# Prompt depthwise convolution as column-tiled matmuls on replicated, shifted inputs

## The chip, the cores and the metric

One Trainium2 chip, eight cores, one program on all of them. Each core works on one prompt sequence (2048 tokens) and on 16 sample sequences of 4 tokens, with its own copy of the weights in HBM, and no core waits for another. The time of a run is that of the slowest core, in device microseconds (us). Of the engines of a core this document speaks of PE (TensorE), ACT (ScalarE), DVE (VectorE), POOL (GpSimd) and SP (SyncE, which here does nothing but issue DMAs).

## What is computed

One layer of a hybrid decoder, width 1024. The part that the change touches is the causal depthwise convolution of the second branch, width 31, over the channels of `u`:

```
h = rmsnorm(x, g_pre);  proj = h @ w_in
q, k, v, z_a, r, glu_in, z_b, g_a, g_b = split(proj)
branch A: gated linear attention over q, k, v with decay from r -> y_a
branch B: glu_a, glu_g = split(glu_in); u = glu_a * sigmoid(glu_g)
          c[t] = b + sum over i in 0..30 of w_dw[i] * u[t - 30 + i]      (each of 1024 channels by itself)
          y_b = (silu(layernorm(c)) * silu(z_b)) @ w_b_out
x = x + (sigmoid(g_a) * y_a + sigmoid(g_b) * y_b) @ w_o
x = x + sigmoid(x @ w_pg) * (p @ w_pe);  y = rmsnorm(x, g_final)
```

The states after the last token of both branches are outputs too.

## The kernel before

The prompt is worked in four tiles of 512 tokens, and then the 64 sample tokens in a fifth (`run_tile`, called five times). The weights come as 25 slabs of 1 MB in bf16 (`wslab` in float32 from HBM in the first tile, cast by the DMA and written back as bf16 to `wbf`; from `wbf` in the later tiles). Three slab buffers rotate. `get_slab` hands out the next slab and issues the loads up to two ahead; a load waits on its queue until PE has read the slab that was in the buffer (`issue_slabs`). In the first tile POOL issues the load, and SP issues the write to `wbf`, which waits for that load; in later tiles SP issues the load.

The convolution runs on PE. For each of eight groups of 128 channels (`conv_filler(c)`) there are 31 matmuls, one for each tap: the weights are a 128x128 diagonal matrix of that tap's coefficients, the moving operand is `u2T[:, c, tap:tap+512]` (channels on partitions, tokens along the row), and all 31 add up in one PSUM bank (L492). The 31 diagonal matrices of a group are one slab of 992 KB, `wdg[c]`, and take their turn in the rotation between slab 9 and slab 10. DVE builds them once, in the first tile (`mk_build`, L823, four pieces for each group, called between the groups of matmuls of the projections by `pending_builds`), in two staging tiles that are also `x1T` and `ogT`, and SP writes each finished group to HBM. A staging tile is reused when its write has landed.

Eight GLU groups (`glu_filler`, L472 and L477, which make `u2T`) and the eight convolution groups are "fillers": `fill(n)` puts them between the steps of the attention loop over four blocks of 128 tokens, one after the scores of a block (L528), three after its outputs (L539, L540, L544). So GLU groups lie in the first two blocks, and convolution groups 0 to 7 in the last two. Two matmuls with ones (L502, L503) gather the layer norm's sums for each group. The projection z_b (L364), with the slabs 10 and 11, follows.

Order on a queue is program order. A `dma` waits through `_waits` for the last writer and the readers of what it writes, and for the last writer of what it reads, and takes its semaphore from the buffer that it is given:

```
    def dma(self, q, out, in_, reads, writes, holder):
        self._waits(q, reads, writes)
...
        q.h.dma_start(out=out, in_=in_).then_inc(holder.sem, 16)
        holder.cnt += 16
        self._mark((holder.sem, holder.cnt), reads, writes)
```

Of the kernel before, what the change touches and what calls it, by code (L numbers as in the profile page):

```python
# [148 lines left out]
def build_program():  # L149
# [13 lines left out]
    cstb_d = dti("cstb", [128, 2048])  # L163
    vec_d = dti("vec", [128, 2048 + 288])
# [7 lines left out]
    wbf = nc.dram_tensor("wbf", [NSLAB_W, 128, SLAB_E], BF16, kind="Internal").ap()  # L172

    with ExitStack() as es:
# [10 lines left out]
        cstb = sbt(es, [128, 2048], BF16)  # L185
        vec = sbt(es, [128, 2048 + 288], F32)
# [6 lines left out]
        junk = sbt(es, [128, 1024], BF16)  # L193
# [37 lines left out]
        wdwT = vec.t[:, 2080:2080 + 248]  # L231
        CB = [cst.b[0], cstb.b[0], vec.b[0]]
# [17 lines left out]
        def tile_slab_list(diagb, first=False):  # L250
            l = []
            if not first:
                for i in range(10):
                    l.append((wbf[i], SLAB_E, castb[i], -1))
                for c in range(8):
                    l.append((wdg[c], DG_E, diagb[c], -1))
# [5 lines left out]
            for c in range(8):  # L262
                l.append((wdg[c], DG_E, diagb[c], -1))
            for i in range(10, 25):
                l.append((wslab[i], SLAB_E, None, i))
            return l
# [67 lines left out]
        def run_tile(es_t, B, T, TS, NS, sample, xsrc, psrc, ydst, tok0, last, xt, next_pro):  # L334
# [147 lines left out]

            def conv_filler(c):
# [255 lines left out]
            for j in range(NS):  # L739
                kb.op(act, lambda h, j=j: h.activation(out=junk.t[0:TS, :], in_=xt.t[0:TS, j, :], func=AF.Square, accum_out=smallv(4)[0:TS, j:j + 1]), [xt.b[j]], [junk.b[0], ss2])  # L740
# [5 lines left out]
        def alloc_bufs(es_t, T, TS, NS, sample):  # L746
# [39 lines left out]
            B["x1T"] = mk([128, 8, T], BF16, 1)  # L786
# [25 lines left out]
        with ExitStack() as es_p:  # L812
# [79 lines left out]
def _bf_exact_consts():  # L892
    cst = np.zeros((128, 768), np.float32)
    cstb = np.zeros((128, 2048), np.float32)
# [19 lines left out]
    cstb[:, 1024:2048] = np.tile(cm.reshape(1, 1024), (128, 1))  # L914
    return cst, cstb
# [64 lines left out]
```

How the kernel before makes its waits and increments, by code:

```python
    def _waits(self, eng, reads, writes):  # L63
        deps = {}
        def add(d):
            if d is None:
                return
            s, v = d
            k = id(s)
            if k not in deps or deps[k][1] < v:
                deps[k] = (s, v)
        for b in reads:
            add(b.w)
        for b in writes:
            add(b.w)
            for d in b.r.values():
                add(d)
        for k, (s, v) in deps.items():
            if eng is self.pe and s is self.pe.sem:
                continue
            if eng.seen.get(k, 0) >= v:
                continue
            eng.h.wait_ge(s, v)
            eng.seen[k] = v
# [10 lines left out]
    def op(self, eng, fn, reads=(), writes=()):  # L97
        self._waits(eng, reads, writes)
        ins = fn(eng.h)
        eng.cnt += 1
        ins.then_inc(eng.sem, 1)
        self._mark((eng.sem, eng.cnt), reads, writes)
# [23 lines left out]
    def barrier(self):  # L126
        for e in self.engs:
            for o in self.engs:
                if o is e or o.cnt == 0:
                    continue
                k = id(o.sem)
                if e.seen.get(k, 0) < o.cnt:
                    e.h.wait_ge(o.sem, o.cnt)
                    e.seen[k] = o.cnt
            for hld in self.dma_holders:
                k = id(hld.sem)
                if e.seen.get(k, 0) < hld.cnt:
                    e.h.wait_ge(hld.sem, hld.cnt)
                    e.seen[k] = hld.cnt
```

## Time and profile before

| | us |
|---|---|
| median of 3 runs (lowest, highest) | 1419.61 (1418.04, 1428.67) |
| the profiled execution | 1423.74 |
| its span, slowest core (core 2) | 1422.2 |
| spans of the eight cores | 1398.5 to 1422.2 |
| PE busy, matmuls | 1167.5 (82%) |
| DVE busy | 500.8 (35%) |
| ACT busy | 445.1 (31%) |
| POOL busy | 106.3 (7%) |

Stretches of the slowest core: the first prompt tile ends near 373 us, the second near 654 us, and the fourth near 1212 us; the sample tile takes the rest. Busy time of PE counts matmuls, which are pipelined; the time between the starts of two matmuls is shorter than the mean that a row gives for one. "Landing" is the time from the issue of a DMA on its queue to the moment when its data is there and its semaphore is full.

### The profile page before, as it was taken

What the parts mean: (1) busy time and instruction counts of PE and PEld (TensorE: products, weight loads), DVE (VectorE), ACT (ScalarE), POOL (GpSimd) and SP (SyncE); (2) the same over time, 40 slices, a digit from 0 to 9 for tenths busy, and PEclk for the clock granted to TensorE, in tenths of its full rate; (3) what the DMA queues carried; (4) which work ended last, traced back from release to release, by engine and by line L of the source; (5) the groups of instructions that cost most, each with busy time, mean ns of one, the idle gap of its engine ahead of it and who ended that gap; (6) DMA issues with size and microseconds to landing.
All of it is one profiled execution on the core that took longest, in us unless ns stands there. A gap on an engine that the chain in (4) does not pass through costs nothing.

```text
span 1422.2 us, 18344 instructions; the slowest of 8 cores (1398.5 to 1422.2 us)
## 1 busy us (share of the span) xinstructions
PE 1167.5 (82%) x6329; PEld 572.6 (40%) x6329; DVE 500.8 (35%) x821; ACT 445.1 (31%) x868; POOL 106.3 (7%) x172
## 2 busy tenths in 40 slices
PE   0887899775999999879999999899999995545545
PEld 0433344332454444334454443444444442234432
DVE  4473213353423114645131256432312454102134
ACT  0412334212524235125242431362334312231210
POOL 1000000000000000001000000010000000401211
PEclk9989999998999999999999999999999997665556
DMA  9989639999554334425443553263434431998996
GB/s 207 263 231 239 189 121 198 213 215 220 193 186 143 136 132 148 130 92 206 165 146 115 149 194 127 90 200 119 144 130 144 155 120 59 231 227 278 339 285 247
DMA packets 48410, 253.43 MB, mean 178 GB/s; under 512 B 4801, under 2 KB 13010, under 8 KB 28960
## 3 DMA queue, kind: packets, MB, share of 16 engines
q1 hardware_dynamic: 25200, 181.43, 36.7%
q0 software_dynamic: 23120, 70.83, 24.0%
q8 instruction: 53, 0.87, 0.2%
q14 instruction: 37, 0.30, 0.1%
HBM read 231.92 MB, written 53.99 MB: 201 GB/s over the span
## 4 chain that ended last, share of the span: by engine, by line
PE 60%; DMA 26%; DVE 5%; issue 4%; ACT 3%; POOL 1%; another core or an unknown queue 0%; DVEq 0%; ACTq 0%; POOLq 0%; SPq 0%
PE ps L492 15%; PE ps L374 11%; PE ps L364 8%; DMA t<-wslab 7%; PE ps L643 6%; DMA wbf<-t 5%; DMA gss<-t 5%; DMA t<-sgla 3%; PE ps L477 3%; PE ps L472 3%; PE ps L685 3%; PE ps L662 3%; DMA wdg<-t 2%; PE ps L424 1%; DMA css<-t 1%
## 5 line engine op out<-in xcount | busy, mean ns | idle before, releaser
L374 PE MATMUL ps<-t 128*128 128x512 bf16 (+1 forms) x952 | 236.3, 401 | 20.0 <-DVE t L689 8.4
L492 PE MATMUL ps<-t 128*128 128x512 bf16 x992 | 221.4, 381 | 3.8 <-DMA t<-wdg 2.9
L364 PE MATMUL ps<-t 128*128 128x512 bf16 (+1 forms) x800 | 147.6, 347 | 17.5 <-DMA t<-wbf 12.9
L374 PEld LDWEIGHTS ps<-t 128*128 128x128 bf16 (+1 forms) x952 | 96.2, 103 | 150.5 <-issue 59.4
L492 PEld LDWEIGHTS ps<-t 128*128 128x128 bf16 x992 | 96.0, 97 | 120.7 <-issue 7.2
L643 PE MATMUL ps<-t 128*128 128x512 bf16 (+1 forms) x640 | 126.4, 359 | 20.7 <-ACT t L644 8.8
L364 PEld LDWEIGHTS ps<-t 128*128 128x128 bf16 x800 | 69.8, 102 | 94.9 <-issue 19.7
L643 PEld LDWEIGHTS ps<-t 128*128 128x128 bf16 x640 | 57.3, 105 | 81.9 <-issue 28.1
L494 ACT ACTIVATE t<-ps,t 128x512 bf16<-128x512 f32 (+1 forms) x40 | 24.5, 613 | 206.4 <-PE ps L492 171.4
L595 DVE SCALAR_TENSOR_TENSOR t<-pst,t 128x512 bf16<-128x512 bf16 (+1 forms) x34 | 23.4, 729 | 185.5 <-PE pst L593 155.5
L644 ACT ACTIVATE t<-ps 128x512 bf16<-128x512 f32 (+1 forms) x80 | 41.6, 521 | 133.3 <-PE ps L643 82.4
L472 PE MATMUL ps<-t 128*128 128x512 bf16 (+1 forms) x320 | 66.8, 356 | 12.2 <-DMA t<-wslab 10.8
L685 PE MATMUL ps<-t 128*128 128x512 bf16 (+1 forms) x320 | 61.5, 355 | 11.8 <-DMA t<-wslab 5.7
L477 PE MATMUL ps<-t 128*128 128x512 bf16 (+1 forms) x320 | 65.4, 351 | 2.6 <-ACT t L583 2.6
L662 PE MATMUL ps<-t 128*128 128x512 bf16 (+1 forms) x320 | 60.2, 351 | 6.9 <-DMA t<-wslab 4.9
L568 DVE SCALAR_TENSOR_TENSOR t<-t,ps 128x256 f32<-128x256 f32 x64 | 30.7, 480 | 65.2 <-DMA gss<-t 59.8
L588 DVE SCALAR_TENSOR_TENSOR t<-t,ps 128x256 f32<-128x256 f32 x64 | 30.7, 480 | 62.4 <-PE ps L544 56.2
L823 DVE SCALAR_TENSOR_TENSOR t<-t 128x1024 bf16<-128x1024 bf16 (+1 forms) x32 | 37.9, 1188 | 32.0 <-DMA wdg<-t 30.0
L324 ACT ACTIVATE t<-pst 128x1024 bf16<-128x1024 bf16 (+1 forms) x17 | 17.0, 999 | 101.7 <-PE pst L322 101.7
L460 DVE SCALAR_TENSOR_TENSOR t<-t,ps 128x512 bf16<-128x512 bf16 x32 | 21.6, 686 | 74.7 <-ACT t L474 37.4
L729 ACT ACTIVATE t<-ps 128x512 f32<-128x512 f32 (+1 forms) x34 | 20.3, 597 | 84.1 <-PE ps L374 77.6
L685 PEld LDWEIGHTS ps<-t 128*128 128x128 bf16 x320 | 28.6, 104 | 44.4 <-issue 15.8
(137 smaller groups left out, 1350.4 us busy)
## 6 DMA issues: line engine op xcount, KB each, us to landing
t<-wbf SPq DMA_DIRECT2D x100, 1024.0 KB, 4.9
t<-wdg SPq DMA_DIRECT2D x40, 992.0 KB, 4.8
t<-wslab POOLq DMA_DIRECT2D x25, 1024.0 KB, 15.9
wbf<-t SPq DMA_DIRECT2D x25, 1024.0 KB, 13.6
t<-x_p POOLq DMA_DIRECT2D x4, 2048.0 KB, 13.9
y_p<-t POOLq DMA_DIRECT2D x16, 512.0 KB, 8.1
t<-sgla POOLq DMA_DIRECT2D x16, 512.0 KB, 18.0
gss<-t POOLq DMA_DIRECT2D x16, 512.0 KB, 12.1
```

What stands on the lines that cost most here:

```text
L364: kb.mm([lambda h, kc=kc, i=i, P=P: h.matmul(P.t[:, 0:T], lhsT=slab.t[:, kc * 512 + lhs_off + i * 128: kc * 512 + lhs_off + (i + 1) * 128] ...
L374: kb.mm([lambda h, kc=kc, P=P: h.matmul(P.t[0:TS, 0:512], lhsT=lhs.t[:, kc, col(j)], rhs=slab.t[:, kc * 512:(kc + 1) * 512], start=(kc == ...
L472: kb.mm([lambda h, kc=kc, P=P: h.matmul(P.t[:, 0:T], lhsT=slg.t[:, kc * 512 + ii * 128: kc * 512 + (ii + 1) * 128], rhs=hT.t[:, kc, :], st ...
L477: kb.mm([lambda h, kc=kc, P=P: h.matmul(P.t[:, 0:T], lhsT=sla.t[:, kc * 512 + (2 + ii) * 128: kc * 512 + (3 + ii) * 128], rhs=hT.t[:, kc, ...
L492: fns = [lambda h, tap=tap, P=P, dg=dg, c=c: h.matmul(P.t[:, 0:T], lhsT=dg.t[:, tap * 128:(tap + 1) * 128], rhs=u2T.t[:, c, tap:tap + T], ...
L568: kb.op(dve, lambda h, hd=hd: h.scalar_tensor_tensor(out=so.t[:, hd, :], in0=S0f[r_].t[:, hd, :], scalar=Eb.t[:, hd, 48 + sq_:49 + sq_], i ...
L588: kb.op(dve, lambda h, hd=hd: h.scalar_tensor_tensor(out=S.t[:, hd, :], in0=S.t[:, hd, :], scalar=Eb.t[:, hd, j * TS + TS - 1:j * TS + TS] ...
L643: kb.mm([lambda h, kc=kc, P=P: h.matmul(P.t[:, 0:T], lhsT=slab_.t[:, kc * 512 + i * 128: kc * 512 + (i + 1) * 128], rhs=hT.t[:, kc, :], st ...
L644: kb.op(act, lambda h, P=P: h.activation(out=dst.t[:, di, :], in_=P.t[:, 0:T], func=AF.Tanh, scale=0.5), P.b, [dst.b[di]])
L662: kb.mm([lambda h, kc=kc, i=i, Pa=Pa: h.matmul(Pa.t[:, 0:T], lhsT=sa.t[:, kc * 512 + i * 128: kc * 512 + (i + 1) * 128], rhs=ogT.t[:, kc, ...
L685: kb.mm([lambda h, kc=kc, i=i, Pb=Pb: h.matmul(Pb.t[:, 0:T], lhsT=sbb.t[:, kc * 512 + i * 128: kc * 512 + (i + 1) * 128], rhs=zbT.t[:, kc, ...
L823: kb.op(dve, lambda h: h.scalar_tensor_tensor(out=stg.rearrange("p (t k) -> p t k", k=128)[:, t0:t1, :], in0=ident_b.unsqueeze(1).broadcas ...
```

## The change

For the prompt tiles the 31 matmuls with diagonal weights become 32 matmuls with 128x32 weights. A group of 128 channels is taken as four sets of 32 channels (g). A tile `U4` holds, for each set, the 32 channels four times, one below the other on the partitions, each copy shifted by one token more (`i_` = 0 to 3). One matmul then handles four taps of 32 channels: its weights are four 32x32 diagonal blocks, its output goes to 32 partitions of PSUM, and `tile_position=(0, 32 * g)` places it in the columns of the array that belong to them. Eight steps q, of four taps each, cover the 31 taps and an empty one.

The shifted copies are made by DMA: `rep_dma(c)` issues 16 DMAs from SBUF to SBUF on SP, each of 32 partitions x 540 bf16 (34 KB). `U4` has two buffers; the copies for group c+1 are issued ahead of the matmuls of group c. The packed weights of eight groups are two slabs of 1 MB (`wdp`), in place of eight diagonal slabs; DVE builds them in the first tile ahead of the diagonal ones, which the sample tile still uses. To make room, `x1T` now lies on the first half of `A2`, `junk` is smaller, the sum of squares of the final norm writes to `on`, and the staging tiles of the builds are `ogT` (packed groups and even diagonal groups) and `U4` (odd ones).

```diff
+            def rep_dma(c):
+                U4 = B["U4"]
+                for g in range(4):
+                    for i_ in range(4):
+                        kb.dma(sp, U4.t[32 * i_:32 * (i_ + 1), c % 2, g, 0:540], u2T.t[32 * g:32 * (g + 1), c, i_:i_ + 540], [u2T.b[c]], [U4.b[c % 2]], U4.b[c % 2])
+
             def conv_filler(c):
...
-                dg = get_slab()
+                if sample:
+                    dg = get_slab()
+                else:
+                    if c % 4 == 0:
+                        cst_["pw"] = get_slab()
+                    dg = cst_["pw"]
+                    U4 = B["U4"]
+                    if c == 0:
+                        rep_dma(0)
+                    if c + 1 < 8:
+                        rep_dma(c + 1)
...
-                    fns = [lambda h, tap=tap, P=P, dg=dg, c=c: h.matmul(P.t[:, 0:T], lhsT=dg.t[:, tap * 128:(tap + 1) * 128], rhs=u2T.t[:, c, tap:tap + T], start=(tap == 0), stop=(tap == 30)) for tap in range(31)]
-                kb.mm(fns, dg.b + [u2T.b[c]], P.b)
+                    fns = [lambda h, g=g, q=q, P=P, dg=dg, c=c: h.matmul(P.t[32 * g:32 * (g + 1), 0:T], lhsT=dg.t[:, (c % 4) * 1024 + g * 256 + q * 32:(c % 4) * 1024 + g * 256 + (q + 1) * 32],
+                                                                           rhs=U4.t[:, c % 2, g, 4 * q:4 * q + T], start=(q == 0), stop=(q == 7), tile_position=(0, 32 * g))
+                           for q in range(8) for g in range(4)]
+                kb.mm(fns, dg.b + ([u2T.b[c]] if sample else [B["U4"].b[c % 2]]), P.b)
...
-                kb.op(act, lambda h, j=j: h.activation(out=junk.t[0:TS, :], in_=xt.t[0:TS, j, :], func=AF.Square, accum_out=smallv(4)[0:TS, j:j + 1]), [xt.b[j]], [junk.b[0], ss2])
+                kb.op(act, lambda h, j=j: h.activation(out=on.t[0:TS, :], in_=xt.t[0:TS, j, :], func=AF.Square, accum_out=smallv(4)[0:TS, j:j + 1]), [xt.b[j]], on.b + [ss2])
...
+            def mk_pack(c):
+                def f():
+                    stg_t = B["ogT"]
+                    stg = stg_t.t.rearrange("p a b -> p (a b)")
+                    kb.op(dve, lambda h: h.scalar_tensor_tensor(out=stg[:, (c % 4) * 1024:(c % 4 + 1) * 1024].rearrange("p (a b) -> p a b", b=32),
...
+                    if c % 4 == 3:
+                        kb.dma(sp, wdp[c // 4], stg, stg_t.b, [packb[c // 4]], packb[c // 4])
+                return f
+            for c in range(8):
+                pending_builds.append(mk_pack(c))
```

How this moves the instructions, at three places. First, SP in the second prompt tile, from the load of the last GLU slab on. `wbf`, `wdg` and `wdp` are the weights in HBM, `t` are tiles in SBUF, and s1_pe, s3_dve and the like are the semaphores that an instruction waits for. Before:

```order
L122 DMA t<-wbf 128x4096 [waits s37_d_t6_0_sp,s1_pe]
L122 DMA t<-wdg 128x3968 [waits s35_d_t7_0_sp,s1_pe]
L122 DMA t<-wdg 128x3968 [waits s36_d_t8_0_sp,s1_pe]
L122 DMA t<-wdg 128x3968 [waits s37_d_t6_0_sp,s1_pe]
L122 DMA t<-wdg 128x3968 [waits s35_d_t7_0_sp,s1_pe]
L122 DMA t<-wdg 128x3968 [waits s36_d_t8_0_sp,s1_pe]
```

Now (s40_d_t21_0_sp and s41_d_t21_1_sp are the semaphores that the copies into the two buffers of `U4` themselves raise):

```order
L122 DMA t<-wdp 128x4096 [waits s37_d_t7_0_sp,s1_pe]
L122 DMA t<-wdp 128x4096 [waits s38_d_t8_0_sp,s1_pe]
L122 DMA t<-wbf 128x4096 [waits s39_d_cast10_sp,s57_d_t6_0_sp,s1_pe]
L122 DMA t<-t 32x540 [waits s3_dve,s40_d_t21_0_sp]
L122 DMA t<-t 32x540 [waits s40_d_t21_0_sp] x15
L122 DMA t<-t 32x540 [waits s3_dve,s41_d_t21_1_sp]
L122 DMA t<-t 32x540 [waits s41_d_t21_1_sp] x15
L122 DMA t<-t 32x540 [waits s3_dve,s40_d_t21_0_sp,s1_pe]
L122 DMA t<-t 32x540 [waits s40_d_t21_0_sp] x15
```

The 128 copies of a tile stand behind the load of the first z_b slab, and the load of the second z_b slab stands behind 80 of them; every copy waits for the semaphore of the copy before it.

Second, PE at two convolution groups in a row, groups 2 and 3 of the first tile. Before:

```order
L492 MATMUL ps<-t 128x512 x31
L502 MATMUL ps<-t 128x512
L503 MATMUL ps<-t 128x512
L492 MATMUL ps<-t 128x512 x31
L502 MATMUL ps<-t 128x512
L503 MATMUL ps<-t 128x512
```

Now:

```order
L519 MATMUL ps<-t 32x512 [waits s40_d_t21_0_sp]
L519 MATMUL ps<-t 32x512 x31
L531 MATMUL ps<-t 128x512
L532 MATMUL ps<-t 128x512 [waits s2_act]
L519 MATMUL ps<-t 32x512 [waits s41_d_t21_1_sp]
L519 MATMUL ps<-t 32x512 x31
```

Each group now starts with a wait for its copies.

Third, DVE in the first tile, from the first build to the product with the decay that PE's next matmuls wait for (L426 before, L437 now). Before:

```order
L823 SCALAR_TENSOR_TENSOR t<-t 128x1024 [waits s20_d_diag0_sp]
L823 SCALAR_TENSOR_TENSOR t<-t 128x1024 [waits s3_dve] x2
L823 SCALAR_TENSOR_TENSOR t<-t 128x896 [waits s3_dve]
L823 SCALAR_TENSOR_TENSOR t<-t 128x1024 [waits s21_d_diag1_sp]
L823 SCALAR_TENSOR_TENSOR t<-t 128x1024 [waits s3_dve] x2
L823 SCALAR_TENSOR_TENSOR t<-t 128x896 [waits s3_dve]
L426 TENSOR_TENSOR t<-ps,t 128x512 [waits s1_pe,s2_act] x4
```

Now:

```order
L869 SCALAR_TENSOR_TENSOR t<-t 128x1024 [waits s3_dve,s20_d_pack0_sp]
L869 SCALAR_TENSOR_TENSOR t<-t 128x1024 [waits s3_dve] x3
L858 SCALAR_TENSOR_TENSOR t<-t 128x1024 [waits s3_dve,s21_d_pack1_sp]
L858 SCALAR_TENSOR_TENSOR t<-t 128x1024 [waits s3_dve] x2
L858 SCALAR_TENSOR_TENSOR t<-t 128x896 [waits s3_dve]
L858 SCALAR_TENSOR_TENSOR t<-t 128x1024
L858 SCALAR_TENSOR_TENSOR t<-t 128x1024 [waits s3_dve] x2
L858 SCALAR_TENSOR_TENSOR t<-t 128x896 [waits s3_dve]
L437 TENSOR_TENSOR t<-ps,t 128x512 [waits s1_pe,s2_act] x4
```

The packed groups share one staging tile, so that the second four wait for the first write to land, and the first diagonal group for the second write.

## Rows read from the trace of the kernel before

**Rows 1.** The page: engines' busy time, PE, granted clock and DMA in 40 slices.

```profile
PE 1167.5 (82%) x6329; PEld 572.6 (40%) x6329; DVE 500.8 (35%) x821; ACT 445.1 (31%) x868; POOL 106.3 (7%) x172
PE   0887899775999999879999999899999995545545
PEclk9989999998999999999999999999999997665556
DMA  9989639999554334425443553263434431998996
```

**Rows 2.** The page: chain that ended last, and the costliest group of the convolution (busy us, mean ns).

```profile
PE ps L492 15%; PE ps L374 11%; PE ps L364 8%; DMA t<-wslab 7%; PE ps L643 6%; DMA wbf<-t 5%; DMA gss<-t 5%; DMA t<-sgla 3%; PE ps L477 3%; PE ps L472 3%; PE ps L685 3%; PE ps L662 3%; DMA wdg<-t 2%; PE ps L424 1%; DMA css<-t 1%
...
L492 PE MATMUL ps<-t 128*128 128x512 bf16 x992 | 221.4, 381 | 3.8 <-DMA t<-wdg 2.9
```

**Rows 3.** Busy time by stretch: convolution stages of the second and first tile (window, length, engines, clock, DMA).

```profile
463.25:529.37 66.12, 62.10 (x320) 29.23 (x318) 8.60 (x16) 20.31 (x50) 2.40 (x4) 1.00 0.38 129
156.16:227.31 71.15, 64.12 (x321) 29.81 (x320) 8.62 (x16) 20.31 (x50) 4.07 (x7) 0.98 0.50 141
```

**Rows 4.** Timeline of PE, second tile's convolution (start, length, engine, line, count, idle before).

```profile
480.33 6.87 PE L492 MATMUL ps<-t 128*128 128x512 bf16 x31
487.03 0.38 PE L502 MATMUL ps<-t 128*128 128x512 bf16 x1
487.25 0.38 PE L503 MATMUL ps<-t 128*128 128x512 bf16 x1
487.46 6.87 PE L492 MATMUL ps<-t 128*128 128x512 bf16 x31
...
520.22 6.87 PE L492 MATMUL ps<-t 128*128 128x512 bf16 x31
```

**Rows 5.** Waits of SP's queue in the second tile's convolution stage (us, times, longest).

```profile
SPq L85 <- PE ps L492: 60.1, 8, 8.5
SPq L85 <- PE ps L477: 6.5, 1, 6.5
```

**Rows 6.** Timeline of SP: the first two DMAs, then one write and one load alone.

```profile
1.07 0.39 SPq L122 DMA_DIRECT2D t<-cst  x1
1.52 0.42 SPq L122 DMA_DIRECT2D t<-vec  x1
...
90.40 0.32 SPq L122 DMA_DIRECT2D wdg<-t  x1
...
447.51 0.32 SPq L122 DMA_DIRECT2D t<-wdg  x1
```

**Rows 7.** DMAs, 90.3 to 94.3 us: engines' busy share in 40 slices of 0.1 us, and issue.

```profile
DMA  0000000009909709709509509509509700000099
...
wdg<-t SPq DMA_DIRECT2D x1, 992.0 KB, 3.8
```

**Rows 8.** DMAs, 447.4 to 452.4 us: the same, in slices of 0.125 us.

```profile
DMA  0000000099442910979949499994949741000000
...
t<-wdg SPq DMA_DIRECT2D x1, 992.0 KB, 4.6
```

**Rows 9.** DMA issues of the whole run: KB each, median us from issue to landing.

```profile
t<-wbf SPq DMA_DIRECT2D x100, 1024.0 KB, 4.9
...
wdg<-t SPq DMA_DIRECT2D x8, 992.0 KB, 16.2
...
t<-cst SPq DMA_DIRECT2D x1, 384.0 KB, 3.4
```

**Rows 10.** Timeline of PE: the same matmuls at half clock and at full clock.

```profile
39.56 3.57 PE L396 MATMUL ps<-t 128*16 128x512 bf16 x8 [1.43 <-ACT t L324]
43.06 4.68 PE L374 MATMUL ps<-t 128*128 128x512 bf16 x16
...
136.82 3.57 PE L472 MATMUL ps<-t 128*128 128x512 bf16 x8 [4.97 <-DMA t<-wslab]
...
324.37 3.62 PE L374 MATMUL ps<-t 128*128 128x512 bf16 x16
...
373.30 1.89 PE L396 MATMUL ps<-t 128*16 128x512 bf16 x8
```

**Rows 11.** DMA issue of POOL's slab load at 210.2 us (us to landing).

```profile
DMA to landing us min/median/max: 9.3/9.3/9.3
```

**Rows 12.** Timeline of DVE in the first tile, where builds wait for staging writes.

```profile
63.07 5.08 DVE L823 SCALAR_TENSOR_TENSOR t<-t 128x1024 bf16<-128x1024 bf16 x4 [13.73 <-DMA wdg<-t]
...
76.65 2.48 DVE L426 TENSOR_TENSOR t<-ps,t 128x512 bf16<-128x512 f32 x4
...
115.76 0.69 DVE L531 TENSOR_TENSOR t<-ps,t 128x512 bf16<-128x512 f32 x1
```

More of the change, by code:

```diff
@@ L248, in build_program, with conv_slabs, tile_slab_list @@
         castb = [Buf(f"cast{i}") for i in range(NSLAB_W)]
-        def tile_slab_list(diagb, first=False):
+        packb = [Buf("pack0"), Buf("pack1")]
+        def conv_slabs(l, smp):
+            if smp:
+                for c in range(8):
+                    l.append((wdg[c], DG_E, diagb[c], -1))
+            else:
+                for k_ in range(2):
+                    l.append((wdp[k_], SLAB_E, packb[k_], -1))
+        def tile_slab_list(diagb, first=False, smp=False):
             l = []
@@ L254, in tile_slab_list @@
                     l.append((wbf[i], SLAB_E, castb[i], -1))
-                for c in range(8):
-                    l.append((wdg[c], DG_E, diagb[c], -1))
+                conv_slabs(l, smp)
                 for i in range(10, 25):
@@ L261, in tile_slab_list @@
                 l.append((wslab[i], SLAB_E, None, i))
-            for c in range(8):
-                l.append((wdg[c], DG_E, diagb[c], -1))
+            conv_slabs(l, smp)
             for i in range(10, 25):
@@ L293, in build_program @@
         for t_ in range(5):
-            slab_seq.extend(tile_slab_list(diagb, first=(t_ == 0)))
+            slab_seq.extend(tile_slab_list(diagb, first=(t_ == 0), smp=(t_ == 4)))
         def smallv(i, n=4):
@@ L486, in conv_filler @@
                 Pm, Pq = cst_["Pm"], cst_["Pq"]
-                dg = get_slab()
+                if sample:
+                    dg = get_slab()
+                else:
+                    if c % 4 == 0:
[6 more added lines that the diff above has]
+                        rep_dma(c + 1)
                 P = acq()
@@ L785, in alloc_bufs @@
             B["xt"] = [xt_s] if sample else [mk([128, NS, D], F32, NS) for _ in range(2)]
-            B["x1T"] = mk([128, 8, T], BF16, 1)
+            B["x1T"] = TB(B["A2"].t[:, 0:8, :], B["A2"].b[0:8]) if not sample else mk([128, 8, T], BF16, 1)
+            if not sample:
+                B["U4"] = mk([128, 2, 4, 544], BF16, 2)
             B["sgs"] = [mk([128, T], BF16) for _ in range(2)]
@@ L819, in f @@
                 def f():
-                    stg_t = (B["x1T"] if c % 2 == 0 else B["ogT"])
-                    stg = stg_t.t.rearrange("p a b -> p (a b)")[:, 0:DG_E]
+                    if c % 2 == 0:
+                        stg_t = B["ogT"]
+                        stg = stg_t.t.rearrange("p a b -> p (a b)")[:, 0:DG_E]
+                    else:
+                        stg_t = B["U4"]
+                        stg = stg_t.t.rearrange("p a b c -> p (a b c)")[:, 0:DG_E]
                     t0, t1 = piece * 8, min(31, piece * 8 + 8)
@@ L893, in _bf_exact_consts @@
     cst = np.zeros((128, 768), np.float32)
-    cstb = np.zeros((128, 2048), np.float32)
+    cstb = np.zeros((128, 2080), np.float32)
     idx = np.arange(128)
@@ L914, in _bf_exact_consts @@
     cstb[:, 1024:2048] = np.tile(cm.reshape(1, 1024), (128, 1))
+    cstb[:, 2048:2080] = (np.arange(128)[:, None] % 32 == np.arange(32)[None, :]).astype(np.float32)
     return cst, cstb
@@ L947 @@
     cst, cstb = _bf_exact_consts()
-    vec = np.zeros((128, 2048 + 288), np.float32)
+    vec = np.zeros((128, 2048 + 288 + 256), np.float32)
     vec[:, 0:1024] = f(g_pre)[0][None, :]
@@ L955 @@
     vec[:, 2080:2080 + 248] = f(w_dw)[0].reshape(31, 8, 128).transpose(2, 1, 0).reshape(128, 248)
+    wpad = np.zeros((32, 1024), np.float32)
+    wpad[0:31] = f(w_dw)[0]
+    vec[:, 2336:2336 + 256] = wpad.reshape(8, 4, 8, 4, 32).transpose(1, 4, 2, 3, 0).reshape(128, 256)
     if _NC is None:
```

18 lines of the change are left out of this document (13 added, 5 removed).

## The prediction

> **What bounds the kernel now.** I read the page first. PE is busy 82% of the span and is nearly full in every slice of the prompt tiles, at a granted clock of 0.9 to 1.0; DVE, ACT and POOL are at 35%, 31% and 7% [rows 1]. In the chain of waits PE's lines lead, and the largest single one is the convolution, L492, with 15%; its 992 matmuls keep PE busy for 221.4 us, and only 2.9 us of idle time before them is put down to its diagonal slabs [rows 2]. So less PE work in the convolution is worth time, as long as nothing else takes its place.
>
> Then the stretch itself. In the second tile the convolution stage, from the end of the last GLU matmul to the start of the z_b projection, takes 66.1 us, with PE busy for 62.1 of them at full clock, and the DMA engines 38%; in the first tile it takes 71.15 us [rows 3]. One group of 31 matmuls starts 6.70 us before the next matmul (480.33 to 487.03), which is 0.216 us for one of them; groups start 7.1 to 8.2 us apart [rows 4]. The reader is to see that PE waits for nothing there. The queue that waits is SP: through practically the whole stage it stands behind PE's reads of a slab (60.1 and 6.5 us, the latter begun before the stage) [rows 5]. It has one load to issue for each group, and no hurry. The change gives just this queue new work.
>
> **What it removes.** Per prompt tile, 8 x 31 x 0.216 = 53.6 us of PE's 66.1, and six of eight slab loads of the convolution. The loads were hidden behind PE, so they give nothing, apart from the wait for the first diagonal slab in the first tile, which lies within the 71.15.
>
> **What it adds on PE.** 32 matmuls a group in eight steps of four column tiles. No row shows column tiles, so their cost lies between four at once (eight passes of 512 columns) and one after another (32 passes). At half clock eight passes take 3.57 us [rows 10], so a group costs 3.6 us or 14.3. I take 3.6, since the four write to different partitions and use different columns; both ends matter little, as will be seen. The Trainium skill, "TensorE: Matmul & The Clock Gate", Part 3, has three column tiles of 512 columns measured at 2.38 times the speed of one after another. By it a group would take about a third of 14.3, and the sum below would move by some 5 us.
>
> **What it adds on SP.** This decides. `rep_dma` gives each of its 16 copies the same buffer to write and the same semaphore. `_waits` adds a wait for the last writer of the buffer, and for the second to sixteenth copy that is the copy before. The order of SP's instructions shows it: fifteen copies in a row, each waiting for the semaphore that the one before raises. So a group does not cost 16 issues, but 16 round trips from issue to landing, one after the other, and a tile 128 of them, on one queue. Nothing can overlap them: the two buffers of U4 change nothing, since the copies of group c+1 stand behind those of group c.
>
> The length R of a trip has no row of its own. Three rows bound it. The write of 992 KB at 90.40 us, which reads SBUF as the copies do, has its first packets at 91.2 and its last at about 93.5 [rows 6, 7], and lands 3.8 us after the issue. So 3.8 - 2.3 = 1.5 us of it is not transfer. Each of the 16 engines moved 62 KB in those 2.3 us, 27 KB per us, so the two rows of 1080 bytes that a copy gives each engine take 0.1 us. From the end of one issue to the next on SP is 0.06 us (1.46 to 1.52) [rows 6]. Together R = 1.66, say **1.7 us**. From below: the load at 447.51, with packets from 448.3 to 451.6 and 4.6 us to landing, leaves 1.3 us outside its packets [rows 6, 8], hence R = 1.45. From above: the load of `cst` lands after 3.4 us [rows 9], of which its 24 KB for each engine explain 0.9, hence R = 2.5 + 0.16, about 2.65. I take the write, as it has the same source, the same queue and no other traffic beside it.
>
> The Trainium skill, "DMA: Bandwidth & Descriptors", section "Anatomy of one DMA", puts a fixed cost of about 2.0 us on a DMA of any size (fitted for GpSimd's path) and warns that transfers under 64 KB are mostly overhead. By it R would be 2.1 and the time about 2313 us. It speaks against this change, and so do the rows, with a somewhat shorter trip.
>
> **The sum for tiles 2 to 4.** After the last GLU matmul SP issues the first z_b load (0.4 us), then the copies. The stage becomes:
> - 0.4 for that issue, and 0.4 for the second z_b load, which stands behind 80 copies. PE needs it only after the stage, and it no longer waits for anything.
> - 128 x 1.7 = 217.6 for the copies.
> - 2 x 2.8 = 5.6, since the copy behind each of the two loads has to wait in the same queue until 1 MB is through: 4.9 us from its issue [rows 9], less 0.4 and 1.7.
> - 3.6 for the last group's matmuls. Those of groups 0 to 6, the attention steps, the transposes and the sums lie beside copies (27 us a group) and cost nothing. Were that cover gone, they would cost PE's own 12 us and more.
> - 3.5 from the last group to z_b: 2.3 now (527.1 to 529.4 [rows 3, 4]), and more as PE will be at half clock after waits of 20 us and more.
> - 2.8 for the return of the clock: after an idle stretch eight matmuls took 3.57 us, not 1.89, and the next 16 took 4.68, not 3.62 [rows 10].
>
> That is 233.9 against 66.1, or +167.8 us a tile and +503.4 for three.
>
> **The first tile.** Here POOL loads the z_b slab in float32 when the last GLU slab is free, SP's write of it to `wbf` waits for the landing, and all copies stand behind that write: 9.3 us [rows 11] and 0.4. Then 217.6; 3.4 for copies behind two writes (a lone one lands in 3.8 [rows 7], less 0.4 and 1.7, twice); 0.4; 3.6; 3.5; 2.8. That is 241.0 against 71.15, +169.9.
>
> Ahead of it, DVE. Eight more builds of about 1.2 us, and the first ones reuse one staging tile: the second four wait for the first write as the third diagonal group does now (13.73 us, until 63.07), then the first diagonal group waits for the second write. L426 comes at 76.65 now [rows 12]; with packs until 68.1, a write of some 11 us (an estimate between the lone 3.8 [rows 7] and the usual 16.2 [rows 9]) and two diagonal groups of 5 each it comes at 89 to 90, 13 us later, and PE's next matmuls wait for it. Later builds wait in turn, so L531 (115.76 now) can be late by up to 35 if writes take the usual 16.2 us [rows 9, 12]; with PE late, fewer loads compete with them. I take +15, between 0 (all of it hidden) and +35.
>
> The sample tile keeps its matmuls, loads and sizes: 0. So do the other edits (`x1T` on the half of A2 that z_b no longer needs when it is written, the sum of squares into `on`, a wider constant): each waits only for what is long done.
>
> **Sum:** 503.4 + 169.9 + 15 = +688 us, from 512 trips mainly; in general the change is 512 R - 182. On the profiled execution, 1423.7, it gives 2112; that one was 4 us above the median, so I predict **2108 us**.
>
> **Rivals.**
> - **The chain of trips, R from 1.4 to 2.3: 0.80.** 2108 at 1.7; the ends give 1954 and 2415. For it: the waits in SP's order, the landings. This is the forecast.
> - **Longer trips, above 2.3: 0.10.** If a small copy behaves as the `cst` load, R is 2.65 and the time 2594. Against: that load was the first on its queue, with others beside it.
> - **Shorter trips, under 1.4: 0.06.** The fixed parts of rows 7 and 8 overlap for a copy within SBUF; at R = 1.0 the time is 1750. Against: the first packet alone comes 0.8 us after the issue.
> - **Issue bound, and faster: 0.02.** If a wait on the copy ahead costs nothing, as when its semaphore is full at once, SP pays only its 0.32 us an issue [rows 6]. The sum is zero at R = 182/512 = 0.356 us, and below that the saved matmuls win: at 0.32 it is -18, so 1401 us. Against: no landing in the trace comes near 0.36.
> - **The array does not take four tiles at once.** The convolution then is not shorter on PE, the change doesn't do what it says, but only the last group of a tile shows it: 4 x 10.7 = +43, 2151 us, inside the forecast's range. I give it one chance in four. With copies that cost nothing it would decide the sign; with this chain it can't.
> - Anything else: 0.02, half of it near no change.
>
> **Range and chances.** R dominates: 51 us for each 0.1. From 1.45 (1980) down by what a shorter prologue saves (15) gives 1965; on the other side R = 2.2 gives 2364, and tiles in a row or a longer prologue 2400. 1965 to 2400 leaves out the two outer cases and the edges, about 2 in 10. About 1% is what a measurement of this kernel can tell from no change. Slower by more: 0.97; within it: 0.01; faster by more: 0.02.
>
> **What the profile after would show.** The convolution stage of a prompt tile is 215 to 250 us long, with SP's copies filling it, each issued 0.05 us after the landing of the one ahead; the median landing of the `t<-t` copies is 1.6 us. PE waits in L519 for the copies, about 24 us a group, with the granted clock at half there. Concurrent tiles show as a group of 32 matmuls within 4 us at half clock. In the first tile the first group starts some 10 us later behind the slab load, and L437 near 90 us. The prediction is wrong if the copies are issued 0.3 us apart, if their landing is outside 1.4 to 2.3 us, if SP is through long before PE, or if the stages explain less than nine tenths of the difference.

## The result, and the profile after

The changed kernel takes 2173.3 us (median of ten runs; lowest 2170.1), the kernel before, run beside it, 1421.0: 1.530 times as long (95% interval 1.526 to 1.534). Some runs of a kernel are some per cent longer, with the cores of one die at a lower granted clock; the ratios and comparisons here leave such runs out. The profiled execution has a span of 2168.5 us on its slowest core, against 1422.2. Here is its page, the lines that answer to [rows 1] and [rows 2]; in the costliest group the idle time before the matmuls stands after the bar, with what ended most of it:

```profile
PE 1077.0 (50%) x6361; PEld 520.5 (24%) x6361; DVE 510.7 (24%) x829; ACT 445.5 (21%) x868; POOL 106.5 (5%) x172
PE   3654111188794111197991121598931112993554
PEclk9877555598997555599995555799975555996655
DMA  9694011089652001143540010334420011428997
...
L519 PE MATMUL ps<-t 128*32 128x512 bf16 x1024 | 114.0, 624 | 822.8 <-DMA t<-t 822.8
```

The convolution's matmuls cost 114.0 us in place of 221.4, and PE is busy for 90 us less. But it now waits 822.8 us for `t<-t`, the shifted copies. The four valleys in PE's slices are the four convolution stages. In them the granted clock is 0.5, half speed, and the DMA engines are almost idle too: a busy share of 0 to 2 tenths. Nobody works; everyone waits for one thing after another. Its trips:

```profile
L122 SPq DMA_DIRECT2D t<-t x512: 507/507/592, 194.7 to 1831.6; - x171
L122 SPq DMA_DIRECT2D t<-wbf x100: 319/320/548, 574.8 to 2144.5; - x100
...
SPq L85 <- DMA t<-t: 656.2, 480, 5.8
```

The first two rows are SP's issues by what they move: count, then min/median/max in ns of the issue itself. The last is from the waits of SP's queue: it stood 656.2 us, 480 times, behind one of its own copies. That is 15 waits for each of 32 groups. The copies' median landing is 1.80 us.

The stretches that answer to [rows 3], second and first tile (same columns; the clock is the 0.56):

```profile
673.50:919.55 246.05, 38.85 (x330) 16.49 (x329) 8.62 (x16) 20.31 (x50) 2.40 (x4) 0.56 0.10 28
184.50:441.47 256.97, 39.71 (x329) 15.78 (x328) 8.61 (x16) 20.39 (x50) 4.25 (x7) 0.56 0.13 34
```

And PE in the first of them, which answers to [rows 4]: a group is 3.60 us of work behind 22.68 us of waiting, the first one behind 32.87.

```profile
707.21 3.60 PE L519 MATMUL ps<-t 128*32 128x512 bf16 x32 [32.87 <-DMA t<-t]
...
735.99 3.60 PE L519 MATMUL ps<-t 128*32 128x512 bf16 x32 [22.68 <-DMA t<-t]
```

**Where the 746 us went.** From the last GLU matmul to the start of z_b the four tiles grew by 185.8, 179.7, 181.7 and 182.9 us, 730.1 together. The last GLU matmul of the first tile starts 28.4 us later (155.9 to 184.3). All the rest is 12 us shorter, nearly all of it in the sample tile (209.4 to 198.1). Those two figures compare the slowest core of one run with that of another. From the start of the fourth tile's z_b to the end, the eight cores of the kernel before take 322.5 to 337.5 us and those of the changed one 314.9 to 332.2, with medians of 329.1 and 327.6, so most of the 11 us is the spread between cores. 730.1 + 28.4 - 12.2 = 746.3.

### The profile page after: what moved, and what is told of

It is laid out like the page before. It is cut to its first block, busy times and chain, and to the rows that moved or that the text cites. A ratio compares the mean times of both kernels' runs of the same rounds, so it can differ in the third digit from the quotient of the medians.

```text
span 2168.5 us, 19483 instructions; the slowest of 8 cores (2135.0 to 2168.5 us)
## 1 busy us (share of the span) xinstructions
PE 1077.0 (50%) x6361; PEld 520.5 (24%) x6361; DVE 510.7 (24%) x829; ACT 445.5 (21%) x868; POOL 106.5 (5%) x172
## 4 chain that ended last, share of the span: by engine, by line
DMA 58%; PE 31%; issue 4%; DVE 3%; SPq 1%; ACT 1%; POOL 1%; DVEq 0%; another core or an unknown queue 0%; ACTq 0%; POOLq 0%
DMA t<-t 42%; PE ps L385 7%; PE ps L375 5%; DMA t<-wslab 5%; PE ps L672 4%; DMA gss<-t 3%; PE ps L483 3%; PE ps L488 3%; DMA t<-sgla 2%; DMA wbf<-t 2%; PE ps L714 2%; PE ps L691 2%; DMA wdg<-t 2%; DMA wdp<-t 1%; DVE t L858 1%
## 5 line engine op out<-in xcount | busy, mean ns | idle before, releaser
L519 PE MATMUL ps<-t 128*32 128x512 bf16 x1024 | 114.0, 624 | 822.8 <-DMA t<-t 822.8
L519 PEld LDWEIGHTS ps<-t 128*32 128x32 bf16 x1024 | 40.3, 138 | 882.9 <-issue 882.9
L375 PEld LDWEIGHTS ps<-t 128*128 128x128 bf16 x800 | 70.4, 102 | 93.4 <-issue 19.1
L672 PEld LDWEIGHTS ps<-t 128*128 128x128 bf16 x640 | 57.4, 105 | 76.4 <-issue 22.2
L612 ACT ACTIVATE t<-ps,t 128x256 bf16<-128x256 f32 (+1 forms) x68 | 32.2, 474 | 33.1 <-POOL t L610 28.4
```

The lines of the kernel that those rows point to most:

```text
L375: kb.mm([lambda h, kc=kc, i=i, P=P: h.matmul(P.t[:, 0:T], lhsT=slab.t[:, kc * 512 + lhs_off + i * 128: kc * 512 + lhs_off + (i + 1) * 128] ...
L519: fns = [lambda h, g=g, q=q, P=P, dg=dg, c=c: h.matmul(P.t[32 * g:32 * (g + 1), 0:T], lhsT=dg.t[:, (c % 4) * 1024 + g * 256 + q * 32:(c % ...
L612: kb.op(act, lambda h, hd=hd: h.activation(out=on.t[0:TS, hd * 256:(hd + 1) * 256], in_=oview(hd), func=AF.Copy, scale=smallv(3)[0:TS, hd: ...
L672: kb.mm([lambda h, kc=kc, P=P: h.matmul(P.t[:, 0:T], lhsT=slab_.t[:, kc * 512 + i * 128: kc * 512 + (i + 1) * 128], rhs=hT.t[:, kc, :], st ...
```

## The experiments

The theory after the result: the time is the chain of one copy's landing and the next one's issue. The rivals are that the copies cost what they are (their number, their bytes, SP's 0.51 us for each), and that column tiles don't run at once. All ratios are to the kernel before, run beside each of three sets of experiments (e1 to e4; e5 to e8; e9 to e11), each set on another chip; it took 1424.7, 1426.4 and 1419.0 us there, so across sets the ratios compare better than the times. "Stage" is the time from the start of the last GLU matmul to z_b on the slowest core, given for the four tiles in order; it is 71.4, 66.5, 66.5 and 67.4 us before, and 257.1, 246.3, 248.2 and 250.3 in the changed kernel.

### One wait for a group (e1)

```diff
-                        kb.dma(sp, U4.t[...], u2T.t[...], [u2T.b[c]], [U4.b[c % 2]], U4.b[c % 2])
+                kb.dma_n(sp, [(U4.t[...], u2T.t[...]) for g in range(4) for i_ in range(4)], [u2T.b[c]], [U4.b[c % 2]], U4.b[c % 2])
```

`dma_n` waits once, issues all 16 copies on one semaphore, and marks the buffer once with the full count.

> The same 512 copies in the same order on SP, but the 16 copies of a group are issued behind one wait (for the group's input and for the buffer) and the matmuls wait for the full count of all 16. Theory (the loss is the chain of waits, one round trip of 1.86 us for each copy): SP now pays its issue alone, 0.51 us a copy by the changed kernel's trace, so 65 us a tile in place of 239; convolution stage of tiles 2 to 4 about 77 us, time about 1490 us (1450 to 1530), so still slower than before, by 4 to 8%. Rival (small copies within SBUF are slow by themselves, in the DMA engines, whoever waits for them): the stage stays above 200 us and the time above 2000. Second rival (matmuls in 32 columns, or PE's low clock, cost the time): stage far above 77 us with SP idle in it.

Measured: 1564.9 us (1562.7 to 1570.7), ratio 1.098 (1.092 to 1.104); stages 109.4, 90.6, 91.3 and 93.5. The same 512 copies, without the waits between them, save 608 of the 752 us. The chain is shown. The size was missed by 75 us, though: in a row the copies are issued some 0.62 us apart, not 0.51, which makes 10 us a group and explains 56 of the 75 (512 x 0.11).

```profile
L135 SPq DMA_DIRECT2D t<-t x512: 507/575/1712, 196.3 to 1217.3; - x171
...
560.90 3.60 PE L530 MATMUL ps<-t 128*32 128x512 bf16 x32 [4.71 <-DMA t<-t]
570.89 3.61 PE L530 MATMUL ps<-t 128*32 128x512 bf16 x32 [5.42 <-DMA t<-t]
```

The issue itself grows to a median of 575 ns, and PE's groups now start 10 us apart, mostly still behind the copies. That the bound has moved from the trips to SP's issuing is what e8 puts to the test.

### Half of the copies (e2)

```diff
-                for g in range(4):
+                for g in range(2):
```

> The changed kernel with its chain, but only the copies of channel sets 0 and 1 (8 of 16 a group); the other half of U4 keeps old content, so the prompt's convolution is left half undone. Everything on PE is the same. Theory: 64 trips less a tile, 4 x 64 x 1.86 = 476 us less, about 1697 us. If the time were in PE (column tiles, half clock) or in a fixed cost of each group, less than a quarter of that would go.

Measured: 1701.1 us (one run); stages 138.1, 127.7, 128.6 and 130.3. The time goes with the number of trips: 256 fewer take 472 us off, 1.84 for each, which is also what the spacing of the copies shows (1.86).

### No copies (e3)

```diff
             def rep_dma(c):
-                U4 = B["U4"]
-                for g in range(4):
...
+                return
```

> The changed kernel without any copy: the matmuls read U4 as it stands (set to 0.5 at the start), so the prompt's convolution is left out in effect, while PE, ACT and the slab loads do the same. It prices the packed matmuls alone. Theory: four column tiles work at once, so a group of 32 takes about 1.9 us at full clock, a stage of tiles 2 to 4 is 28 to 30 us in place of 66.5, and the time is about 1300 us (1280 to 1320): 4 x 37 less, 28 more ahead of the first tile's attention for the builds. Rival (tiles one after another): 6.9 us a group and about 1450 us.

Measured: 1347.3 us (1344.0 to 1352.1), ratio 0.945 (0.941 to 0.950). This is what the matmuls would give without any copy, and it gains less than I expected: the stages are 41.5 to 43.2 us, not 28 to 30. PE's timeline of the second tile shows both halves of it.

```profile
462.57 1.91 PE L516 MATMUL ps<-t 128*32 128x512 bf16 x32
...
469.81 0.59 PE L528 MATMUL ps<-t 128*128 128x512 bf16 x1 [5.33 <-ACT t L520]
470.19 0.63 PE L529 MATMUL ps<-t 128*128 128x512 bf16 x1
470.75 3.60 PE L516 MATMUL ps<-t 128*32 128x512 bf16 x32
...
490.13 0.59 PE L528 MATMUL ps<-t 128*128 128x512 bf16 x1 [5.37 <-ACT t L520]
```

First, 32 matmuls in 1.91 us at full clock: four column tiles run at once, since eight matmuls take 1.89 [rows 10]. The rival "one after another" falls. Second, PE gets ahead of others. The layer norm's sums (L528) wait 5.3 us, twice a tile, for ACT's copy of the convolution's result, and ACT does that in order, behind its part in the norm of the attention output, which waits for POOL:

```profile
465.98 2.17 ACT L609 ACTIVATE t<-ps,t 128x256 bf16<-128x256 f32 x4 [1.66 <-POOL t L607]
...
468.99 0.68 ACT L520 ACTIVATE t<-ps,t 128x512 bf16<-128x512 f32 x1
```

After each such wait the next group runs at half clock, 3.60 us. The granted clock over the stage is 0.84.

```profile
458.00:499.70 41.70, 28.59 (x331) 12.08 (x329) 8.63 (x16) 20.09 (x50) 2.40 (x4) 0.84 0.18 58
```

### One wait, and the diagonal builds later (e4)

```diff
-            for c in range(8):
-                for piece in range(4):
-                    pending_builds.append(mk_build(c, piece))
...
+                if ti == 1:
+                    for c in range(8):
+                        for piece in range(4):
+                            pending_builds.append(mk_build(c, piece))
```

> As e1_one_wait, and the builds of the diagonal slabs, which only the sample tile reads, are made in the second prompt tile in place of the first. It prices the builds' part of the change. Theory (28 us of the loss come from DVE's waits for staging writes in the first tile, 15 were expected): 28 to 45 us less than e1_one_wait, since 32 builds and their waits leave the stretch in which the DMA engines are full, and the second tile hides them: about 1455. Rival (the first tile's start is bound by the slab loads anyway): within 10 us of e1_one_wait.

Measured: 1532.7 us, ratio 1.0745 (1.069 to 1.080), 32 less than e1. The last GLU matmul of the first tile starts at 134.7, against 184.9 in e1 and 155.9 before. So it is the builds, with their shared staging tiles, that held the first tile up; the kernel before had paid some 21 us for them too. Of the 50 us that this start comes earlier, 8 are lost again ahead of the second tile's stage (233.9 to 242.1 us after z_b of the first), where PE now waits 9.2 us for a product that DVE makes behind the builds; the rest goes in small parts over the stages and the fourth tile.

### Copies on two queues (e8)

```diff
-                kb.dma_n(sp, [... for g in range(4) for i_ in range(4)], ...)
+                kb._waits(pool, [], [U4.b[c % 2]])
+                kb.dma_n(sp, pr(0) + pr(1), [u2T.b[c]], [U4.b[c % 2]], U4.b[c % 2])
+                kb.dma_n(pool, pr(2) + pr(3), [u2T.b[c]], [B["U4p"][c % 2]], B["U4p"][c % 2])
```

> As e4_late_builds (no chain, late builds), but of the 16 copies of a group SP issues eight and POOL the other eight, each behind one wait. In e4_late_builds SP issued a copy every 0.63 us and a group took 10.1 us. Theory (once the chain is gone, the issue rate of one queue is the bound): about 5.1 us a group on each queue, stage of tiles 2 to 4 from 92 to about 55 us, time about 1390 us (1360 to 1420). Rival (the DMA engines or SBUF are the bound for many small copies): 85 us or more a stage and 1510 us or more.

Measured: 1398.7 us, ratio 0.981 (0.978 to 0.983); stages 75.6, 60.7, 58.2 and 55.5.

```profile
L135 POOL DMA_DIRECT2D t<-t x256: 496/496/599, 140.8 to 1048.4; - x128
L135 SPq DMA_DIRECT2D t<-t x256: 507/575/1530, 151.3 to 1048.0; - x128
```

The 16 copies of e4, issued half by SP and half by POOL, take 134 us off it. So e1 and e4 were bound by the issuing on one queue, not by the DMA engines. The 256 issues of 496 ns are also what POOL's busy time grows by (106.7 us in e4, 232.3 here).

### Fewer, larger moves through HBM (e5)

```diff
+                    kb.dma(sp, scr[k], u2T.t[:, k, 0:544], [u2T.b[k]], [scrb[k]], scrb[k])
...
-                        kb.dma(sp, U4.t[...], u2T.t[...], [u2T.b[c]], [U4.b[c % 2]], U4.b[c % 2])
+                kb.dma_n(sp, [(U4.t[32 * i_:32 * (i_ + 1), c % 2, :, 0:540], scr[c].rearrange("(g p) t -> p g t", g=4)[:, :, i_:i_ + 540]) for i_ in range(4)], [scrb[c]], [U4.b[c % 2]], U4.b[c % 2])
```

It has e4's builds. Each group of `u` is written to HBM once when it is ready, and read back by four DMAs, each of which sets one shift for all four sets of channels. The loads of groups 0 and 1 are issued after GLU groups 3 and 5.

> As e4_late_builds, but the copies go through HBM: each group of 128 channels is written once, right after its GLU group, and read back shifted in four DMAs (32 channels x 4 sets x 540 each, 138 KB), those of groups 0 and 1 ahead of the convolution. Five issues a group in place of 16, two of them trips that nothing waits for at once. Theory (what counts is how many DMAs stand in a row ahead of PE): the stage of tiles 2 to 4 nears the 41.7 us of e3_no_copies, about 45 to 50 us; the first tile still waits some 20 us for slab loads ahead of SP's writes; time about 1360 us (1330 to 1390). Rival (DMA data itself, 1080-byte rows, 4.4 MB a tile, is the bound): stage of 70 us or more and 1450 us or more.

Measured: 1344.8 us (1336.1 to 1352.9), ratio 0.943 (0.937 to 0.949); stages 68.0, 45.0, 45.7 and 48.0.

```profile
L135 SPq DMA_DIRECT2D t<-scr x128: 302/429/1478, 134.2 to 1008.8; - x128
L122 SPq DMA_DIRECT2D scr<-t x32: 319/338/852, 123.7 to 971.5; - x32
...
t<-scr SPq DMA_DIRECT2D x128, 135.0 KB, 5.5
```

Each load takes 5.5 us to land, three times a copy within SBUF, and it matters little: with 160 issues in place of 512, and the loads issued ahead, PE waits for them 12 times and 39.4 us in the whole run. The second and third of PE's rows here show what is left, the wait behind ACT as in e3, and 2.69 us for a load:

```profile
457.79 1.91 PE L537 MATMUL ps<-t 128*32 128x512 bf16 x32
...
468.78 0.59 PE L549 MATMUL ps<-t 128*128 128x512 bf16 x1 [5.35 <-ACT t L541]
...
472.49 3.60 PE L537 MATMUL ps<-t 128*32 128x512 bf16 x32 [2.69 <-DMA t<-scr]
```

### The write-back one step later (e6)

```diff
-                    kb.dma(sp, wbf[wi], sl.t[:, 0:ne], sl.b, [castb[wi]], castb[wi])
+                    state["wb"] = lambda wi=wi, sl=sl, ne=ne: kb.dma(sp, wbf[wi], sl.t[:, 0:ne], sl.b, [castb[wi]], castb[wi])
```

e5, with SP's write of a freshly cast slab held back until the next slab is issued, so that loads of `U4` don't stand behind a write that waits.

> As e5_dram, and in the first tile SP's write of a slab to wbf is put behind the next slab's load in program order, so that SP does not stand in front of the shifted loads waiting for a slab to land. Theory: 10 to 20 us less than e5_dram, all of it in the first tile's convolution stage. Rival (the first tile is bound by its slab traffic): within 5 us of e5_dram.

Measured: 1340.9 us, ratio 0.941 (0.938 to 0.944). The total is 4 us shorter, within what the two intervals leave open, and as the rival had it. The first tile's stage is 9.4 us shorter on the slowest cores (68.0 to 58.6), but the profiled run of e5 is one of the slower two of its four (1351.5 and 1352.9 us against 1338.0 and 1336.1); in the median of the eight cores the stage goes from 64.3 to 59.6. So some 5 us of gain in the stage is all that the cores bear out.

### Projection and convolution groups mixed (e7)

```diff
-                    if k == 3:
-                        rep_dma(0)
-                    if k == 5:
-                        rep_dma(1)
+                    ld_["g"] = k + 1
+                    try_loads()
...
```

e6, with the fillers in the order GLU 0, 1, 2, convolution 0, 1, GLU 3, 4, and so on, and the packed slabs moved in the rotation to suit.

> As e6_late_write, with the GLU and the convolution groups mixed over the four attention blocks (two dense GLU groups and a convolution group after each block's outputs), and the slabs in that order. In e3_no_copies PE waited twice 5.3 us a tile for ACT and POOL's norm of the attention output, which the 31 dense matmuls used to hide, and fell to half clock once each time. Theory: those waits find cover again, 4 x (10 to 15) = 40 to 60 us less than e6_late_write, about 1300 us (1280 to 1330). Rival (the cover was not what is missing, the wait moves to the shifted loads, which now have less lead): within 15 us of e6_late_write.

Measured: 1407.6 us, ratio 0.989 (0.985 to 0.993): 67 us slower than e6, where I expected a gain. The order was to give ACT and POOL time; it took the loads' lead away and put GLU behind ACT as well.

```profile
PE ps L549 <- DMA t<-scr: 84.3, 12, 19.0
...
471.04 3.38 PE L549 MATMUL ps<-t 128*32 128x512 bf16 x32 [4.35 <-DMA t<-scr]
...
481.56 1.89 PE L514 MATMUL ps<-t 128*128 128x512 bf16 x8 [2.52 <-ACT t L654]
...
533.81 3.60 PE L549 MATMUL ps<-t 128*32 128x512 bf16 x32 [6.39 <-DMA t<-scr]
```

A group's data is now written only one or two groups before it is read back, and PE waits 84.3 us for these loads, against 34.1 in e6. The rival had named this wait, but put its cost at no more than 15 us.

### Copies of a quarter of the length (e9)

```diff
-                        kb.dma(sp, U4.t[..., 0:540], u2T.t[..., i_:i_ + 540], ...)
+                        kb.dma(sp, U4.t[..., 0:136], u2T.t[..., i_:i_ + 136], ...)
```

> The changed kernel with its chain and all 512 copies, but each copy takes only 136 of the 540 columns (the rest of U4 keeps old content, so most of the prompt's convolution is left undone). It asks what a trip of 1.86 us is made of. By the trace of the changed kernel: 1.11 us from the issue to the first packet, of which 0.51 are SP's own, 0.37 in which packets move, 0.34 to the landing, 0.06 to the next issue. Theory (the trip is fixed cost, the issue and the landing): a quarter of the bytes takes at most 0.1 us off a trip, so 1.77 to 1.84 us, time 2120 to 2160 us. Rival (the rows of 1080 bytes and SP's 0.51 us grow with the length): trip about 1.5 us, time about 1990 us.

Measured: 2111.2 us (one run), 62 below the changed kernel. Landing 1.69 in place of 1.80, spacing 1.75 in place of 1.86, and SP's issue is 507 ns all the same:

```profile
L122 SPq DMA_DIRECT2D t<-t x512: 507/507/595, 193.6 to 1771.8; - x171
SPq L85 <- DMA t<-t: 600.3, 480, 4.7
```

So some 0.15 us of a trip is bytes (0.11 for three quarters of them) and the rest is fixed. That is slightly more for the bytes than I expected: the time lies 9 us below the 2120 that I had as the lowest. The rival that the copies are slow because of what they move falls.

### Builds spread over two tiles (e10)

```diff
-                for _ in range(2):
+                for _ in range(2 if tok0 == 0 else 1):
...
-                if ti == 1:
-                    for c in range(8):
+                if ti in (1, 2):
+                    for c in range(4 * ti - 4, 4 * ti):
```

e6, with half of the diagonal groups built in the second tile and half in the third, one piece at a time in place of two.

> As e6_late_write, with the builds of the diagonal slabs half in the second and half in the third tile, one between two groups of matmuls. In e4_late_builds to e7_interleaved PE waited some 12 us in the second tile for DVE, which had 16 builds queued ahead of L426's product. Theory: 8 to 15 us less than e6_late_write, about 1330 us. Rival (the wait comes back in the third tile): within 4 us.

Measured: 1318.7 us (1314.2 to 1321.6), ratio **0.929** (0.927 to 0.932); stages 60.7, 44.8, 44.3 and 44.8. By the ratios it is some 17 us faster than e6 (22 by the times), more than the 8 to 15 that I expected, and 7% faster than the kernel before. The gain lies where it was looked for. In e6 PE stood here in the second tile:

```profile
PE ps L458 <- DVE t L454: 12.3, 1, 12.3
```

In e10 this wait is gone from the second tile, and the time from z_b of the first tile to the last GLU matmul of the second falls from 245.0 to 230.0 us (median of the eight cores), while the same stretch of the third stays at 213.7. No work is left out of it: it is the version to keep.

### The sums two groups later (e11)

```diff
-                if "pend" in cst_:
-                    cst_.pop("pend")()
+                if len(cst_.setdefault("pend", [])) >= (1 if sample else 2):
+                    cst_["pend"].pop(0)()
```

> As e10_spread_builds, and the layer norm's sums of a convolution group are taken two groups later, not one, and the attention's update banks of PSUM are given back ahead of its output banks. In e3_no_copies PE stood twice 5.3 us a tile before the sums of a group whose ACT copy lies behind the norm of the attention output. Theory: PE then runs two more groups in that wait, 4 x 4 to 8 us less than e10_spread_builds, about 1310 us. Rival (as with e7_interleaved the wait only moves, to the shifted loads or to ACT): within 6 us.

Measured: 1320.3 us, ratio 0.929 (0.926 to 0.932): no change to e10. In the second tile's stage the wait for ACT is mostly gone, and the wait for the loads has taken its place:

```profile
PE ps L539 <- DMA t<-scr: 12.3, 3, 9.5
...
PE ps L539 <- ACT t L632: 3.9, 1, 3.9
```

## Why the prediction was right, and where it was not

The forecast was 2108 us, the result 2173: inside the range, by the mechanism named. Term by term:

**The chain of trips: right, one term mis-sized, one step wrong.** SP's queue waited 480 times for its own copies, and e1 and e2 show that it is these waits, and how many. The mis-sized term is R: 1.86 us from issue to issue, not 1.66, rounded to 1.7. The anatomy of one copy, issued at 701.42, in SP's timeline (first row; it holds this issue and the next, and the second row, of a window that begins later, gives the next one's start) and in 40 slices of 0.05 us from 701.4:

```profile
701.42 2.40 SPq L122 DMA_DIRECT2D t<-t  x2
...
703.31 3.03 SPq L122 DMA_DIRECT2D t<-t  x3
...
DMA  0000000000000000000000035542000000000000
```

The first packet comes 1.11 us after the issue, the last is through by about 702.9, the data has landed at 703.25, and the next issue is at 703.31. So 1.11 + 0.34 = 1.45 us of the trip lie outside the packets, where I had 1.5; 0.37 lie within them, where I had 0.1; and 0.06 are as forecast. The part of R that was mis-sized is the time in which packets move. I had worked it out as two rows of 1080 bytes at the rate of a whole slab. One such row does take an engine only some 0.05 us in this trace, but the 16 engines don't begin together, and their first and last packets are 0.3 to 0.4 us apart.

That the 1.5 came out is luck in part. I had read it from the write of a slab as 0.8 us ahead of the packets and 0.7 behind them [rows 7]; a copy has 1.1 and 0.34. SP's issue of that write takes 0.32 us [rows 6], but that of a copy of 32 partitions within SBUF 0.507, and e9 shows the same with a quarter of the bytes. This explains 0.19 of the later first packet: I had let the issue time of one shape stand for another. 512 trips by 0.16 are 82 us, more than the whole difference of 65.

The step that failed is "nothing can overlap them: the copies of group c+1 stand behind those of group c". They stand behind them in the queue, but the first copy into the other buffer waits for the other semaphore, not for the sixteenth copy. It is issued 0.6 to 0.7 us after that one (1.3 where the load of the second z_b slab stands between them), and so a group is 15 waits, not 16 (480, not 512, above). The listing of SP's order showed it, in the semaphore of the first copy, and I had read past it; the sentence under it, that every copy waits for the one before, holds for 15 of 16. The missing wait gives back some 1.2 us at most boundaries between groups.

**The stage of the second tile: 233.9 predicted, 246.05 measured.** The difference is 21.8 us from R (128 x 0.17, with the mean spacing of 1.87), -7.6 from the boundaries, +2.1 from copies that land beside slab loads (7.7 in all, not 5.6: those behind the two loads landed after 4.7 and 4.8 us, near the 4.5 forecast, and two others after 2.7 and 2.4), and -3.9 from the end of the stage: 6.05 us from the last landing to z_b, where I had 9.9 with the clock's return.

**The matmuls: right.** 3.60 us for 32 at half clock, 1.91 at full clock, where one matmul after another would be some 14.3 and 7.6 us (estimates, four times the eight of [rows 10]). The Trainium skill, "TensorE: Matmul & The Clock Gate", Part 3, has three column tiles at 2.38 times the speed of one after another; with four this kernel gets the full four, at 1.91 us for the passes that eight whole matmuls do in 1.89 [rows 10].

**The first tile: 169.9 predicted, 185.8 measured** for the stage, by the same terms as in the others, with one copy that took 6.3 us to land, and **the prologue: 15 predicted, 28.4 measured**, inside the 0 to 35. Its first half came as forecast:

```profile
65.90 5.22 DVE L869 SCALAR_TENSOR_TENSOR t<-t 128x1024 bf16<-128x1024 bf16 x4 [20.71 <-DMA wdp<-t]
...
78.93 2.56 DVE L858 SCALAR_TENSOR_TENSOR t<-t 128x1024 bf16<-128x1024 bf16 x2 [7.82 <-DMA wdp<-t]
...
89.34 2.48 DVE L437 TENSOR_TENSOR t<-ps,t 128x512 bf16<-128x512 f32 x4
...
137.71 5.08 DVE L858 SCALAR_TENSOR_TENSOR t<-t 128x1024 bf16<-128x1024 bf16 x4 [12.73 <-DMA wdg<-t]
```

L437 is at 89.34, where I had 89 to 90. The second half was the later builds, which I had hoped would find faster writes: one waited 12.73 us for a write, and PE stood 25.82 us behind DVE:

```profile
90.17 2.04 PE L441 MATMUL ps<-t 128*128 128x512 f32 x2 [20.78 <-DVE t L437]
...
154.26 0.37 PE L568 MATMUL ps<-t 128*128 128x256 bf16 x1 [25.82 <-DVE t L560]
```

e4 shows that the builds are the cause. The sample tile, taken as 0, came out 11 us shorter on the slowest cores, within the spread between cores.

**The rivals.** Longer trips, shorter trips and the bound by issues fall with the landing of 1.80. The issue bound has a sequel: with the waits gone (e1) SP pays 0.62 us a copy, above the 0.356 from which the saved matmuls would win, so that the change would be slower even then, as it was. The figure 0.32, which made that rival faster than before, was of the wrong shape too. Tiles in a row fall with e3.

**Of a fixed cost.** The trip is mostly fixed: with a quarter of the bytes it still takes 1.75 us (e9). The Trainium skill, "DMA: Bandwidth & Descriptors", section "Anatomy of one DMA", puts the fixed part at about 2.0 us; the trace here has 1.69 to the landing for the short copies, issued by SP, so the direction agrees and the number is lower. By 2.0 the forecast would have been 140 us too high, by my rows it was 65 too low.

**What stays open:** why SP takes 507 ns for these copies and 320 for a slab's load (the number of partitions and SBUF at both ends were not taken apart), and why the engines begin a small copy 0.3 us apart.

## What to carry to other kernels

Read which semaphore each DMA in a row waits for: when a helper ties a wait to the buffer, many small DMAs into one buffer are a chain of round trips (1.86 us each here), while one wait for the whole set made the same copies 3 times denser. Before the trips, count the issues: 16 of them in a row took 10 us on one queue, and fewer, larger DMAs that landed later (5.5 us) but were issued ahead beat them by 188 us (e4, e5; number and lead were changed together; e7, with a shorter lead, gave 67 us back). And when matmuls get shorter, look at who was hidden behind them: of the 37 us that a convolution stage could have lost (66 to the 29 that PE is busy in e3), a third went to waits (the stage takes 42), nearly all of them before sums that need ACT's copy, and a half clock followed each of the two long ones.

## What the hardware showed that I had not expected

- The issue of a DMA on SP is not one number: 319 ns for a slab's load or write, 302 at best for a load of four rows by 32 partitions from HBM, 507 for 32 partitions from SBUF to SBUF, whether of 34 KB or 8.5 KB; and 16 of these in a row come 0.62 us apart.
- Four column tiles of 128x32 weights run at once, without a loss that shows: 32 matmuls in 1.91 us at full clock.
- Half clock after a short stop: behind a wait of 5.3 us the next group ran in 3.60 us, not 1.91 (e3).
- A copy of 34 KB whose rows take an engine some 0.05 us each still has packets for 0.37 us, as the 16 engines begin one after another.
